# Prompt attention on one core: window keys stacked low over high, low query products 64 rows deep, all scores of a head in one step

## The diff under test

The window key arrays are stacked the other way round: low keys in the group's own rows, high keys in the other rows (ScalarE makes one more rounded copy for each of the two groups in the mLSTM stage). The low query now stands in both halves instead of over zeros (one more subtraction of 64x512 on GpSimd per batch in place of two early memsets per group). The low query products are taken 64 rows deep: for selected keys in the group's own rows, for window keys in the other rows, issued alternately into different banks. The high query's passes stay 128 rows deep. The two steps of a head become one, which waits for the previous head's four banks together; the steps of VectorE and ScalarE stay where they were.

```diff
@@ first_queries (mLSTM stage)
-        pool.memset(k.q_l0[0][HD:].bitcast(F32), 0.0)
...
+        pool.tensor_tensor(k.q_l0[0][HD:], src[0:HD], k.q_hh[0][0:HD].bitcast(F32), ALU.subtract)
@@ keys, ScalarE and VectorE (mLSTM stage)
+                    if c < 2 * NG and c % 2:
+                        act.copy(key_parts(c)[2], src)
                     act.copy(h, src).then_inc(s_keys_h, 1)
...
+                    if c - 1 < 2 * NG and (c - 1) % 2:
+                        l = h
                     dve.tensor_tensor(l, src, h.bitcast(F32), ALU.subtract)
@@ queries of a batch, GpSimd
-                    if b % QT < 2:
-                        pool.memset(q_l0[b % 2][other].bitcast(F32), 0.0)
...
+                    pool.tensor_tensor(q_l0[b % 2][other], src, q_hh[b % 2][own].bitcast(F32), ALU.subtract)
@@ scores, TensorE
-            def scores_slc(u):
+            def scores(u):
...
+                own, other = own_rows(g), other_rows(g)
                 if b:
                     pe.wait_ge(s_q, b)
                 if u:
-                    pe.wait_ge(s_ta, u)
-                keys = (qt + 1) * P
+                    pe.wait_ge(s_tb, u)
+                first, keys = max(0, qt - WT + 1) * P, (qt + 1) * P
+                low = []
+                for bank, w, rows, k0 in ((0, 0, own, 0), (2, 1, other, first)):
+                    low.append([(ps[:, bank + a // 512, 0:min(512, keys - k0 - a)], q_l0[b % 2][rows, i, :],
+                                 k.keys_hl[g][w][rows, k0 + a:k0 + a + min(512, keys - k0 - a)])
+                                for a in range(0, keys - k0, 512)])
+                for products in itertools.zip_longest(*low):
+                    for product in products:
+                        if product:
+                            pe.matmul(*product, start=True, stop=False)
                 for a in range(0, keys, 512):
                     m = min(512, keys - a)
-                    pe.matmul(ps[:, a // 512, 0:m], q_hh[b % 2][:, i, :], k.keys_hl[g][0][:, a:a + m],
-                              start=True, stop=False)
-                    mm = pe.matmul(ps[:, a // 512, 0:m], q_l0[b % 2][:, i, :], k.keys_hl[g][0][:, a:a + m],
+                    mm = pe.matmul(ps[:, a // 512, 0:m], q_hh[b % 2][:, i, :], k.keys_hl[g][0][:, a:a + m],
                                    start=False, stop=True)
                 mm.then_inc(s_a, 1)
-
-            def scores_win_cmp(u):
-                b, i = u // HG, u % HG
-                g, qt = batches[b]
-                if u:
-                    pe.wait_ge(s_tb, u)
-                first, keys = max(0, qt - WT + 1) * P, (qt + 1) * P
                 for a in range(0, keys - first, 512):
                     m = min(512, keys - first - a)
-                    ks = k.keys_hl[g][1][:, first + a:first + a + m]
-                    pe.matmul(ps[:, 2 + a // 512, 0:m], q_hh[b % 2][:, i, :], ks, start=True, stop=False)
-                    pe.matmul(ps[:, 2 + a // 512, 0:m], q_l0[b % 2][:, i, :], ks, start=False, stop=True)
-                pe.matmul(ps[:, 3, P:P + HD], q_hh[b % 2][:, i, :], k.cmp_hl[g][:], start=True, stop=False)
-                pe.matmul(ps[:, 3, P:P + HD], q_l0[b % 2][:, i, :], k.cmp_hl[g][:], start=False, stop=True)\
+                    pe.matmul(ps[:, 2 + a // 512, 0:m], q_hh[b % 2][:, i, :],
+                              k.keys_hl[g][1][:, first + a:first + a + m], start=False, stop=True)
+                pe.matmul(ps[:, 3, P:P + HD], q_l0[b % 2][:, i, :], k.cmp_hl[g][:], start=True, stop=False)
+                pe.matmul(ps[:, 3, P:P + HD], q_hh[b % 2][:, i, :], k.cmp_hl[g][:], start=False, stop=True)\
                   .then_inc(s_b, 1)
@@ order of TensorE's steps
             for u in range(HG):
-                scores_slc(u)
-                scores_win_cmp(u)
+                scores(u)
             for x, (b, n, _) in enumerate(tiles):
                 for s in steps_at(b, n):
-                    (scores_win_cmp if s % 2 else scores_slc)((b + 1) * HG + s // 2)
+                    if s % 2 == 0:
+                        scores((b + 1) * HG + s // 2)
```

More of the change, by code:

```diff
@@ L8 @@
 import math
+import itertools
 from contextlib import ExitStack
```

## The computation

```python
# per block of 128 queries, per head (slopes: ALiBi)
s_c = q @ kc.T * scale - sl * dist_c        # 63 compressed keys
imp = sums of softmax(s_c) over a group     # picks the top 16 blocks of 64 rows: with 1024 rows, all valid blocks
s_s = q @ ks.T * scale - sl * dist_s        # selected keys, up to the query's position
s_w = q @ kw.T * scale - sl * delta         # window keys, the last 512 and the own block
o = g0 * softmax(s_c) @ vc + g1 * softmax(s_s) @ vs + g2 * softmax(s_w) @ vw
```

## The kernel as it stood

| what | value |
|---|---|
| median of 3 runs | 2002.3 us (2001.91 to 2002.63) |
| the profiled execution's own time | 2004.83 us, span 2002.6 us |
| TensorE matmul busy over the span | 1911.8 us (95%) |
| VectorE busy over the span | 1177.5 us (59%) |
| first and last selected scores pass | 500.2 and 754.9 us from the start |
| stretch 600 to 640 us: busy | PE 39.94, DVE 27.93, ACT 29.55, POOL 23.27 of 40 us; granted clock 1.00 |
| stretch 500 to 520 us: busy | PE 16.46, DVE 11.34 of 20 us; granted clock 0.56 |
| VectorE's pass over 640 window scores | 820 ns mean, x32 |
| GpSimd's query subtraction, 64x512 | 1279 ns mean, x15 |

### Profiler output for the unedited kernel

The page is one execution under the profiler, slowest core; times in us unless marked ns, Lnnn a source line. Parts: engine busy times, 40 slices in busy tenths (PEclk is TensorE's granted clock), DMA queues, the critical chain, the costliest instruction groups (busy, mean ns, idle before and its releaser), DMA issues.

```text
span 2002.6 us, 34288 instructions
## 1 busy us (share of the span) xinstructions
PE 1911.8 (95%) x13738; PEld 1740.8 (87%) x13738; DVE 1177.5 (59%) x2127; ACT 825.4 (41%) x1645; POOL 413.8 (21%) x413
## 2 busy tenths in 40 slices
PE   7999999997899998999899999999999999999997
PEld 6999999986666654666899999999999999999997
DVE  6987956166676764424333376866666666545734
ACT  4232332255777773323322255533333333334533
POOL 1444322110765773332000013000000000000000
PEclk7999999987899998999999999999999999999999
DMA  5455532100100016465533334222222222742234
GB/s 199 143 158 181 173 129 86 41 27 18 32 1 10 34 32 202 142 219 152 175 85 90 85 97 133 67 83 76 86 76 85 76 85 78 273 163 67 88 117 141
DMA packets 212780, 210.47 MB, mean 105 GB/s; under 512 B 22902, under 2 KB 180828, under 8 KB 207311
## 3 DMA queue, kind: packets, MB, share of 16 engines
q1 hardware_dynamic: 200119, 158.22, 26.1%
q0 software_dynamic: 7104, 39.46, 5.8%
q10 hardware_dynamic: 5400, 10.61, 1.7%
HBM read 173.98 MB, written 38.43 MB: 106 GB/s over the span
## 4 chain that ended last, share of the span: by engine, by line
PE 49%; DVE 1%; issue 0%; ACT 0%; ACTq 0%; DVEq 0%
PE banks L3679 22%; PE banks L89 13%; PE banks L3695 11%; PE banks L3755 2%; PE banks L3639 0%; PE banks L3714 0%; PE banks L3721 0%; DVE x_rstd_cols L3365 0%; DVE o_w_l L3312 0%; PE banks L3609 0%; DVE x_square_sums L3356 0%; ACT o_w_h L3090 0%; ACT final_square L3213 0%; DVE mixed_parts L3383 0%; DVE ffn_w_l L3390 0%
## 5 line engine op out<-in xcount | busy, mean ns | idle before, releaser
L3679 PE MATMUL banks<-mixed_parts,ffn_w_h 128*128 128x264 f32 x2464 | 400.7, 284 | 0.0
L3679 PEld LDWEIGHTS banks<-mixed_parts,ffn_w_h 128*128 128x128 f32 x2464 | 341.7, 188 | 0.0
L3679 PE MATMUL banks<-mixed_parts,ffn_w_l 128*128 128x264 f32 x1232 | 252.7, 284 | 0.7 <-DVE x1T L3456 0.7
L3695 PE MATMUL banks<-mixed_parts,ffn_w_h 128*128 128x264 f32 x1232 | 199.5, 284 | 0.0
L3679 PEld LDWEIGHTS banks<-mixed_parts,ffn_w_l 128*128 128x128 f32 x1232 | 192.6, 188 | 0.9 <-issue 0.9
L3695 PEld LDWEIGHTS banks<-mixed_parts,ffn_w_h 128*128 128x128 f32 x1232 | 170.1, 188 | 0.0
L89 PE MATMUL banks<-fm_hT_h,fm_w_l 128*128 128x352 f32 x648 | 148.1, 337 | 0.4 <-DVE hT_l L918 0.4
L89 PE MATMUL banks<-hT_l,fm_w_h 128*128 128x352 f32 x648 | 141.5, 327 | 0.0
L89 PE MATMUL banks<-fm_hT_h,fm_w_h 128*128 128x352 f32 x648 | 141.1, 326 | 0.0
L680 POOL TENSOR_TENSOR fm_w_l<-fm_raw,fm_w_h 128x512 fp32r<-128x512 f32 x54 | 91.9, 1703 | 228.4 <-ACT fm_w_h L754 228.3
L3695 PE MATMUL banks<-mixed_parts,ffn_w_l 128*128 128x264 f32 x616 | 125.7, 285 | 1.9 <-DVE mixed_parts L3399 1.9
(11 more groups left out here) (541 smaller groups left out, 4129.4 us busy)
## 6 DMA issues: line engine op xcount, KB each, us to landing
ffn_raw<-in_w_ffn_in_dram SPq DMA_DIRECT2D x44, 512.0 KB, 5.2
act_copy<-ffn_act_rows SPq DMA_DIRECT2D x44, 264.0 KB, 2.2
mixed<-act_copy SPq DMA_DIRECT2D x44, 264.0 KB, 5.6
fm_raw<-in_w_in_dram SPq DMA_DIRECT2D x44, 256.0 KB, 3.1
ffn_down_raw<-in_w_ffn_out_dram SPq DMA_DIRECT2D x10, 1024.0 KB, 5.2
early_w_raw<-in_w_in_dram SPq DMA_DIRECT2D x32, 256.0 KB, 3.6
merge_raw<-in_w_in_dram SPq DMA_DIRECT2D x32, 256.0 KB, 2.9
merge_raw<-in_w_o_dram SPq DMA_DIRECT2D x32, 256.0 KB, 3.0
```

The source lines that it names most:

```text
L3679: mm = pe.matmul(ps[:, bank + h, 0:HC], w[:, kt, :], m.mix_r[m.cell(h, kt)][:, m.MIX[name], part, :], start=(fresh and kt == 0 and j == 0) ...
L3695: mm = pe.matmul(ps[:, 2 * j + c, 0:HC], w[g % NSLOT][:, j, :], x[:, c, :], start=(kt == 0 and n3 == 0), stop=(kt == FT - 1 and n3 == 2))
```

## Forecast, written ahead of the run

TensorE was taken to bound the attention. A gain of 16 us less 6 (shape changes), 7 (joint wait) and 1 (ScalarE's copies) left about 2 us gained: 2000 us predicted, 1990 to 2010 holding it 8 times in 10.

## On the chip

New time over old: 1.0192, so slower.

The changed kernel took 2038.76 us (median of 4 runs, 2032.91 to 2047.72) against 2002.18 us before: a ratio of 1.0192, 95% interval 1.0163 to 1.0221, or 36.6 us slower.

What follows compares the result with a forecast made beforehand.

Steps and rivals of the forecast that it cites:

- In the attention TensorE sets the pace: Where the change acts, from 600 to 640 us, TensorE is busy 39.94 of 40 us; VectorE has about 12 us spare.
- The joint wait costs TensorE 5 to 8 us: Heads' scores waiting for all four banks: TensorE loses perhaps 0.5 us a head in short batches, 5 to 8 in all.
- The passes 64 rows deep run side by side: Low passes of a head's scores overlap in different row groups, taking one low pass per head out of TensorE's stream.
- Changes of the array's shape cost 5 to 8 us: At both ends of the low passes: a guessed 0.06 us a change, some 5 to 8 us in 64 heads.
- the 16 us gained: One low pass less per head on TensorE: 2.0 us per head index and group, 16 us over 8 of them.
- ScalarE's extra copies cost 1 us, GpSimd's subtractions hide: ScalarE's two extra copies may cost 1 us in the mLSTM stage; GpSimd's extra subtractions hide.
- The other side: Waits for all banks cost 0.5 us in most heads, or shallow passes do not overlap: 2012 us; chance of slower 0.25.

## Review

### Why the prediction was wrong

The main cause: the scores of a head wait in one step for all four PSUM banks of the head before, and VectorE empties the last two late. With that joint step alone, and the old passes, the kernel took 2045.25 us against 2002.67, 42.6 us more; the whole change took 36.6 us more. TensorE waited 29.6 us for those banks in the changed kernel and 31.0 with the joint step alone, against 4.5 us before.

- **In the attention TensorE sets the pace.** Right, and it made the wait so dear. With 39.94 of 40 us busy in the middle of the attention there was nothing to hide a gap under, and the attention's whole growth of 43.8 us (266.7 to 310.5 in the profiled runs) appears in the span, which grew by 43.0.
- **The joint wait costs TensorE 5 to 8 us. This is the step that failed.** It came to 25 us (29.6 against 4.5). I added up VectorE's own passes over the selected, window and compressed scores (1.23, 0.82 and 0.25 us) as if they followed one another. In the program the window pass is a later step: at eight heads, with 15.1 of the 29.6 us, it stands behind the output sum of the batch before, which waits for a copy on ScalarE, which waits for TensorE's last product with values. In one such place VectorE stood idle for 1.51 us with the window scores ready, and TensorE for 1.78. Before, this did no harm, because the next head's selected scores needed only the selected banks. With VectorE's window pass moved directly behind its selected pass, and nothing else, the waits fell from 29.6 to 8.9 us and the time from 2038.76 to 2017.97 us. The same edit with the old passes brought 2045.25 down to 2013.32.
- **What the gaps do to the clock. Missing from the sum.** The granted clock in the attention fell from 0.96 to 0.89, and to 0.92 with the joint step and the old passes, where the same 1400 instructions were busy 12.1 us longer than before. Of the two levels, 1.2 and 2.4 GHz, TensorE stood at the lower for about 2 x 0.11 x 310.5 = 68 us in the changed kernel and for about 2 x 0.04 x 266.7 = 21 us before (worked out from the mean clock). With most of the gaps filled by products that nobody reads, the clock came back to 0.96 and the time fell to 2029.48 us, 9.3 us less, roughly. The Trainium skill, page "TensorE: Matmul & The Clock Gate", section "What's actually happening", says that the clock is set by how busy the engine has been; the run with the filled gaps agrees. The profile's busy time does not foretell it everywhere, though: with shallow passes in two steps TensorE was busy 9.26 to 10.00 of 10 us in each of the first three strips of the attention, and the clock stayed at 0.50.
- **The passes 64 rows deep run side by side.** Right. Four of them took 0.65 us in the changed kernel, where two of the same width without partners took 0.66.
- **Changes of the array's shape cost 5 to 8 us of the 16 us gained.** Too low. In the same joint step, a head of 640 or more keys took 0.14 to 0.19 us less with the shallow passes than with the old ones, one of 512 keys as long, and shorter ones 0.05 to 0.1 us more: an estimate of 3 to 4 us is left of 16, so the changes of shape took about 12. In the time not even that is seen: with the same order of steps, shallow and old passes gave 2017.97 and 2013.32 us, with overlapping intervals. Without partners, in two steps as before, the shallow passes lose outright: 2039.47 us with hardly a wait, with 0.35 us more a head on the array and a lower clock.
- **ScalarE's extra copies cost 1 us, GpSimd's subtractions hide.** Nothing against it shows. The first scores pass started at 499.4 us instead of 500.2; over all the kernels it started anywhere from 494.8 to 503.5 us, so 1 us can't be seen there. The wait for queries came to 2.0 us in one place, against 0.8 before.
- **The other side was named, but too small.** The strongest case against was a wait of 0.5 us in most heads, or shallow passes that do not overlap, to 2012 us. The waits were fewer and longer (27 places, up to 2.2 us), and the clock was not counted.

What stays open: how the last 12 to 15 us of the joint step, with VectorE's window pass moved right behind the selected one, divide between the waits that are left (8.9 us with the shallow passes, 11.5 with the old) and the clock (0.92 and 0.94); and whether the further fall of the clock from 0.92 to 0.89 in the changed kernel belongs to its shallow passes, as single profiles do not settle it.

### What to carry to other kernels

When two waits are merged into one, the merged wait ends with the later of the two, at the place where the other engine's program has it: read that engine's whole queue between them, and what its entries wait for, not only its own work. In a stretch where TensorE is always busy, count a gap with what it does to the clock. And look first whether the order on the other engine can follow the merge; here three lines, which move VectorE's window pass directly behind its selected pass, gave back 21 of 36.6 us.

### What the runs showed of the hardware

- A pass 64 rows deep beside one in the other 64 rows is free (four in 0.65 us, two in 0.66), while going into that shape and out again costs 0.15 to 0.20 us a step. A pass that halves the rows without a partner only pays: with the two steps kept apart the kernel took 2039.47 us.
- Products that are never read, put into TensorE's waits, raised the clock of the attention from 0.89 to 0.96 and seem to have made the kernel faster (2029.48 us against 2038.76, with intervals that overlap a little). With twice as many it was slower (2055.57).
- Being busy by the profile did not bring the higher clock by itself: with shallow passes in two steps TensorE was busy 9.82, 9.26 and 10.00 us in three strips of 10 us and the clock was 0.50 in each. The kernel before had it at 0.62 and 1.00 in the second and third strip with 8.31 and 9.80 us busy. What makes the difference was not tried.
- A product of plain float32 operands is two instructions in the profile: 13 products of 128 columns were 26 rows and took 3.00 us.
